# Reordered loads around the two ends of the first stage of an encoder layer

### What does this kernel compute?

```python
rq, rk, rv, rg, sq, sk, sv = in_proj(xp, pos, w_in)            # 1024 -> 2816 columns
o_ret, s_fin = retention_prompt(rq, rk, rv)                    # 4 heads of 128
mix = concat([retention_out(o_ret, rg, gn_w),                  # group norm and gate
              swa_prompt(sq, sk, sv, sinks)])                  # 8 query heads, 2 kv heads, window of 3 chunks of 64
x = layer_norm(ALPHA * x + einsum('btm,md->btd', mix, w_out), ln1_w, ln1_b)
h = jnp.square(jax.nn.relu(einsum('btd,df->btf', x, w_up)))    # 1024 -> 4096
y = layer_norm(ALPHA * x + einsum('btf,fd->btd', h, w_down), ln2_w, ln2_b)
```

### What does the change do?

- The output weights are asked for by GpSimd, behind the input weights, instead of by SyncE behind the first transposes.
- SyncE's first transfers come in another order: the first transpose of x ahead of the tables, the sample mask in a transfer of its own, the first transposes ahead of the first residual rows, the third transpose of x ahead of the loop, the layer norm's vectors at the end of step 0.
- A piece of up weights is 256 columns of all 1024 rows instead of 256 rows of all 1024 columns, and TensorE waits for a piece at every second chunk of columns.
- The first group's down weights are asked for after the first stage's loop; the later groups' weights are spread over several units.
- Block 1 of x1T has a buffer that overlaps none of the first stage's, so that 7 x1 tiles instead of 4 are transposed in the loop; to make room, the transposed keys are a ring of 512 columns and two small buffers lie in others.
- Up of unit 1 comes ahead of down of unit 0.

```diff
-UNIT_SEQ = [("down", 0), ("up", 1)]
-for _u in range(2, NU):
+UNIT_SEQ = []
+for _u in range(1, NU):
     UNIT_SEQ += [("up", _u), ("down", _u - 1)]
 UNIT_SEQ.append(("down", NU - 1))
+
+LOAD_AT = {2: (1, 0), 3: (1, 3), 4: (1, 6), 6: (2, 0), 7: (2, 3), 8: (2, 6), 11: (3, 0), 12: (3, 3), 13: (3, 6)}
...
-        x1T = [sb("x1T0", [128, 8, BCOL[0]], BF16)]
+        x1T = [sb("x1T%d" % b, [128, 8, BCOL[b]], BF16) for b in range(2)]
...
-        skT = sb1("skT", [128, SEQ + 64], BF16)
+        skT = sb1("skT", [128, 512], BF16)
...
-        x1T += [sb("x1T%d" % b, [128, 8, BCOL[b]], BF16) for b in range(1, 5)]
+        x1T += [sb("x1T%d" % b, [128, 8, BCOL[b]], BF16) for b in range(2, 5)]
...
-                        if b == 0 and fc == 0 and kc % 2 == 0:
-                            pe.wait_ge(d_wup[bi][kc // 2], use)
-                        ins = pe.matmul(PB[up_bank(fc)][:, 0:ncol], lhsT=wup(bi, kc)[:, fc * 128:(fc + 1) * 128],
+                        if b == 0 and fc % 2 == 0 and kc == 0:
+                            pe.wait_ge(d_wup[bi][fc // 2], use)
+                        ins = pe.matmul(PB[up_bank(fc)][:, 0:ncol], lhsT=wup(bi, fc // 2)[:, kc, fc % 2 * 128:fc % 2 * 128 + 128],
...
-                if 3 <= s < 7:
+                if 3 <= s < 10:
                     x1_cast(X1_ORDER[s - 3])
...
-            for t in BLK[1]:
+            for t in BLK[2]:
                 x1_cast(t)
...
-                    if u <= 3 and fc < len(BLK[u + 1]):
+                    if 2 <= u <= 3 and fc < len(BLK[u + 1]):
                         x1_cast(BLK[u + 1][fc])
...
-                pool.dma_start(out=dst.rearrange("p (k e) -> p k e", k=2),
-                               in_=w_up[i * 256:(i + 1) * 256, grp * 1024:(grp + 1) * 1024].rearrange("(k p) e -> p k e", p=128)
-                               ).then_inc(d_wup[bi][i], 16)
+                c0 = grp * 1024 + i * 256
+                pool.dma_start(out=wup(grp % 2, i), in_=w_up[:, c0:c0 + 256].rearrange("(k p) e -> p k e", p=128)
+                               ).then_inc(d_wup[grp % 2][i], 16)
...
                 elif name == "q":
                     load_up(0, 3)
-                    load_down(0, 0)
-                elif name == "k":
-                    load_down(0, 1)
-                    load_down(0, 2)
-                elif name == "v":
-                    load_down(0, 3)
...
+            load_xb(2)
...
+            pool.dma_start(out=yacc[:, 8:12, :], in_=w_out[0:512, :].rearrange("(k p) m -> p k m", p=128)).then_inc(d_wo, 16)
+            for g in range(2):
+                pool.dma_start(out=yacc[64 * g:64 * g + 64, 12:16, :],
+                               in_=w_out[512 + g * 256:768 + g * 256, :].rearrange("(r d) m -> d r m", d=64)).then_inc(d_wo, 16)
...
                 mix(s)
-                if s == NS - 2:
-                    first_weights("v")
+            load_down(0, 0)
+            load_down(0, 1)
...
             ln_rstd(NS - 2)
+            load_down(0, 2)
+            load_down(0, 3)
...
-            for i in range(4):
-                load_up(1, i)
-            for i in range(4):
-                load_down(1, i)
             for u in range(1, NU):
                 for fc in range(8):
                     square(u, fc)
-                    if u in (6, 11):
-                        grp = 2 if u == 6 else 3
-                        if fc == 0:
+                    if u in LOAD_AT and fc % 3 == 0 and LOAD_AT[u][1] + fc // 3 < 8:
+                        grp, i = LOAD_AT[u][0], LOAD_AT[u][1] + fc // 3
+                        if i == 0 and grp >= 2:
                             pool.wait_ge(p_dn, DN0[u - 1])
...
             load_rtab(0)
+            x_transpose(0)
             sp.dma_start(out=ctab[:, :], in_=ctab_d).then_inc(d_ctab, 16)
             sp.dma_start(out=snk[:, :], in_=sinks).then_inc(d_sink, 16)
             sp.dma_start(out=snk_s[:, :], in_=sinks_s).then_inc(d_sink, 16)
-            x_transpose(0)
             load_rtab(1)
+            sp.wait_ge(d_ck, 16)
+            for b in range(2):
+                sp.dma_start_transpose(out=kS[:, b, 0:128].unsqueeze(1), in_=ckb[:, b, :]).then_inc(d_ckT, 16)
+            sp.dma_start(out=cm_s, in_=cms_d).then_inc(d_cms, 16)
             for b in range(2):
                 sp.dma_start(out=S_s[b][:, :, :], in_=st_in[b].rearrange("h d e -> d h e")).then_inc(d_st[b], 16)
+            sq_transposes(0)
+            x_transpose(1)
+            qk_transpose(0)
             load_x(0)
             load_x(1)
...
-            sp.dma_start(out=yacc[:, 8:12, :], in_=w_out[0:512, :].rearrange("(k p) m -> p k m", p=128)).then_inc(d_wo, 16)
...
+            x_transpose(2)
             for s in range(NS + 1):
...
-                if 4 <= s < 8:
+                if 4 <= s < 11:
                     x1_transpose(X1_ORDER[s - 4])
```

More of the change, by code:

```diff
@@ L26 @@
 _off = 0
-for _n, _w in [("cm", 512), ("cm_s", 256), ("dv", 4), ("dv_s", 4), ("epsg", 4), ("epsg_s", 4), ("gc", 4), ("gc_s", 4),
+for _n, _w in [("cm", 512), ("dv", 4), ("dv_s", 4), ("epsg", 4), ("epsg_s", 4), ("gc", 4), ("gc_s", 4),
                ("nhalf", 4), ("epsl", 1)]:
@@ L69, in make_tables @@
     cms = (valid[:, None] & valid[None, :] & (b_of[:, None] == b_of[None, :]) & (i_loc[None, :] >= i_loc[:, None]))
-    put("cm_s", cms.astype(np.float64)[:, None, :] * np.exp(-16.0 * lg)[None, :, None])
+    cm_s = np.zeros((64, 4, 64))
+    cm_s[:] = cms.astype(np.float64)[:, None, :] * np.exp(-16.0 * lg)[None, :, None]
     put("dv", 128.0 ** -0.5 * np.exp(lg[None, :] * (127.0 - p[:, None])))
@@ L78, in make_tables @@
     put("epsl", np.full((128, 1), LN_EPS / ALPHA ** 2))
-    return tab.astype(np.float32), rt.astype(np.float32)
+    return tab.astype(np.float32), rt.astype(np.float32), cm_s.reshape(64, 256).astype(np.float32)
 COLS = {"sq": (2048, 2560), "skv": (2560, 2816), "q": (0, 512), "k": (512, 1024), "v": (1024, 1536), "g": (1536, 2048)}
@@ L168, in build_nc @@
     rtab_d = din("rtab", [NT, 128, RTW])
+    cms_d = din("cms", [64, 256])
     y_p = dout("y_p", [SEQ, D])
@@ L203, in build_nc @@
         nmr = sb("nmr", [128, 1], F32)
-        lst4 = sb("lst4", [128, 4, 2, 6], F32)
         lmv4 = sb("lmv4", [128, 4, 2], F32)
@@ L274, in build_nc @@
         swaT = [sb1("swaT%d" % i, [128, 512], BF16) for i in range(2)]
-        skf = sb1("skf", [128, 128], F32)
-        svf = sb1("svf", [128, 128], F32)
+        skf = x1bf[0][:, 0:256].bitcast(F32)
+        svf = x1bf[0][:, 256:512].bitcast(F32)
         y6, y7 = yacc[:, 6, :], yacc[:, 7, :]
@@ L284, in build_nc @@
         ckb = y7[:, 512:640].bitcast(BF16).rearrange("p (b e) -> p b e", b=2)
+        cm_s = y7[0:64, 640:896]
         osT = swaT[1][:, 0:128]
@@ L290, in build_nc @@
         hT = [sb("hT%d" % i, [128, 8, 512], BF16) for i in range(2)]
-        x1T += [sb("x1T%d" % b, [128, 8, BCOL[b]], BF16) for b in range(1, 5)]
+        x1T += [sb("x1T%d" % b, [128, 8, BCOL[b]], BF16) for b in range(2, 5)]
         wsp = sb("wsp", [128, 2048], BF16)
-        d_ctab, d_gn, d_ln1, d_ln2, d_sink, d_xc = (sem(n) for n in ("d_ctab", "d_gn", "d_ln1", "d_ln2", "d_sink", "d_xc"))
+        lst4 = sb("lst4", [128, 4, 2, 6], F32)
+        d_ctab, d_cms, d_gn, d_ln1, d_ln2, d_sink, d_xc = (sem(n) for n in ("d_ctab", "d_cms", "d_gn", "d_ln1", "d_ln2", "d_sink", "d_xc"))
         d_win = {n: sem("d_win_" + n) for n in GROUPS}
@@ L339, in n_PT, with wup @@
             return 16 * (s + 1 if cc == 0 else s)
-        def wup(bi, kc):
+        def wup(bi, i):
             if bi == 0:
[L343 to L346, removed]
+                p = WA[:, i * 2048:(i + 1) * 2048]
+            elif i < 3:
+                p = WA[:, 16384 + i * 2048:16384 + (i + 1) * 2048]
+            else:
+                p = wsp[:, :]
+            return p.rearrange("p (k e) -> p k e", k=8)
         def wdn(bi, fc):
@@ L462, in swa_scores @@
                 nk = key_chunks(s, cc)
-                k1 = (2 * (s - 1) + cc + 1) * 64
+                c0 = 2 * (s - 1) + cc + 1 - nk
+                wrap = 8 - c0 % 8
+                runs = [(0, nk)] if wrap >= nk else [(0, wrap), (wrap, nk)]
                 for hf in range(2):
@@ L466, in swa_scores @@
                         gs = slice(64 * g, 64 * g + 64)
-                        ins = pe.matmul(PB[B_SWA[g]][:, hf * 256:hf * 256 + nk * 64],
-                                        lhsT=sqT[p][gs, cc * 256 + hf * 128:cc * 256 + hf * 128 + 128], rhs=skT[gs, k1 - nk * 64:k1],
-                                        start=True, stop=True)
+                        for k0, k1 in runs:
+                            o = (c0 + k0) % 8 * 64
+                            ins = pe.matmul(PB[B_SWA[g]][:, hf * 256 + k0 * 64:hf * 256 + k1 * 64],
+                                            lhsT=sqT[p][gs, cc * 256 + hf * 128:cc * 256 + hf * 128 + 128],
+                                            rhs=skT[gs, o:o + (k1 - k0) * 64], start=True, stop=True)
                 ins.then_inc(p_ss, 1)
@@ L632, in skv_copies @@
```

(43 more changed lines are left out.)

### What did one profiled run look like?

How to read it: one execution, slowest core, us unless ns; L and a number is a source line. 1 busy time by engine, 2 the same in 40 slices (tenths; PEclk the granted TensorE clock), 3 DMA queues, 4 the chain that set the end, 5 groups by cost and what they waited for, 6 DMA issues and landing times.

```text
span 942.0 us, 14222 instructions; the slowest of 8 cores (933.9 to 942.0 us)
## 1 busy us (share of the span) xinstructions
PE 752.8 (80%) x4248; PEld 366.1 (39%) x4248; DVE 431.1 (46%) x949; ACT 256.3 (27%) x578; POOL 434.6 (46%) x518
## 2 busy tenths in 40 slices
PE   1362987788887887378489999999999999988990
PEld 0120443334434433133144455554555545544430
DVE  0121788868888888323001122221222212377786
ACT  0024335434343434121143211112111121133312
POOL 6031366755667568365142325223252232255555
PEclk9996999999999999688689999999999999999995
DMA  9999656768666757813923005600065000011113
GB/s 140 173 202 182 124 105 112 126 114 138 132 119 116 141 107 124 152 29 71 180 47 90 1 1 70 109 1 1 1 90 90 1 1 1 1 67 61 57 45 134
DMA packets 139306, 81.44 MB, mean 86 GB/s; under 512 B 111840, under 2 KB 123072, under 8 KB 139232
## 3 DMA queue, kind: packets, MB, share of 16 engines
q1 hardware_dynamic: 121072, 53.59, 27.7%
q0 software_dynamic: 18160, 26.94, 19.6%
HBM read 71.50 MB, written 9.47 MB: 86 GB/s over the span
## 4 chain that ended last, share of the span: by engine, by line
PE 59%; DMA 13%; issue 9%; DVE 8%; POOL 5%; SPq 4%; ACT 2%; DVEq 0%; POOLq 0%; ACTq 0%
PE pb L552 21%; PE pb L570 21%; PE pb L372 12%; DMA WA<-w_in 5%; DMA x1T<-x1bf 3%; DMA PT<-P 3%; PE pb L525 1%; DMA xT<-xb 1%; SPq L1381 1%; DVE on L933 1%; POOL qk_tm L1081 1%; DVE yacc L944 1%; DVE lst L982 1%; DVE rB L821 1%; DVE rA L819 1%
## 5 line engine op out<-in xcount | busy, mean ns | idle before, releaser
L1281 POOL TENSOR_TENSOR hT<-hr 128x384 bf16<-128x384 bf16 (+2 forms) x160 | 156.6, 983 | 283.4 <-ACT hr L724 273.7
L372 PE MATMUL pb<-WA,xT 128*128 128x512 bf16 (+3 forms) x816 | 188.5, 380 | 82.2 <-DMA xT<-xb 38.0
L552 PE MATMUL pb<-x1T,WA 128*128 128x384 bf16 (+2 forms) x1120 | 218.4, 346 | 27.1 <-ACT hr L724 13.5
L724 ACT ACTIVATE hr<-pb 128x384 bf16<-128x384 f32 (+2 forms) x160 | 82.1, 517 | 352.3 <-PE pb L552 336.4
L973 DVE TENSOR_TENSOR yacc<-yacc,pb 128x512 f32<-128x512 f32 (+1 forms) x102 | 69.4, 686 | 199.1 <-PE pb L570 199.0
L552 PEld LDWEIGHTS pb<-x1T,WA 128*128 128x128 bf16 x1120 | 110.5, 99 | 123.0 <-issue 38.9
L372 PEld LDWEIGHTS pb<-WA,xT 128*128 128x128 bf16 (+1 forms) x816 | 78.5, 103 | 168.4 <-issue 106.6
L570 PE MATMUL pb<-WB,hT 128*128 128x512 bf16 (+1 forms) x544 | 119.4, 379 | 3.5 <-DVE yacc L973 3.5
L570 PE MATMUL pb<-WA,hT 128*128 128x512 bf16 (+1 forms) x544 | 119.3, 379 | 0.0
L570 PEld LDWEIGHTS pb<-WB,hT 128*128 128x128 bf16 (+1 forms) x544 | 52.9, 98 | 67.9 <-issue 5.3
L570 PEld LDWEIGHTS pb<-WA,hT 128*128 128x128 bf16 (+1 forms) x544 | 53.1, 98 | 63.9 <-issue 0.8
(11 more groups left out here) (123 smaller groups left out, 747.0 us busy)
## 6 DMA issues: line engine op xcount, KB each, us to landing
yacc<-xp SPq DMA_DIRECT2D x16, 512.0 KB, 5.0
y_p<-yacc SPq DMA_DIRECT2D x16, 512.0 KB, 2.6
WA<-w_up POOLq DMA_DIRECT2D x14, 512.0 KB, 8.9
WA<-w_in POOLq DMA_DIRECT2D x5, 1024.0 KB, 34.5
xb<-xp POOLq DMA_DIRECT2D x16, 256.0 KB, 5.1
WA<-w_down POOLq DMA_DIRECT2D x8, 512.0 KB, 14.2
WB<-w_down POOLq DMA_DIRECT2D x8, 512.0 KB, 16.5
yacc<-w_out SPq DMA_DIRECT2D x1, 2048.0 KB, 15.5
```

The source lines that it names most:

```text
L372: ins = pe.matmul(PB[BANK[name]][0:R, 0:c1 - c0], lhsT=xT[s % 2][:, kc, 0:R], rhs=w_in_sb(name)[:, kc, :], start=(kc == 0), stop=(kc == 7))
L552: ins = pe.matmul(PB[up_bank(fc)][:, 0:ncol], lhsT=wup(bi, kc)[:, fc * 128:(fc + 1) * 128], rhs=x1T[b][:, kc, :], start=(kc == 0), stop=(k ...
L724: act.activation(hr[n % 2][:, 0:ncol], PB[up_bank(fc)][:, 0:ncol], AF.Relu).then_inc(a_hr, 1)
L1281: TT(hT[u % 2][:, fc, 0:ncol], hr[n % 2][:, 0:ncol], hr[n % 2][:, 0:ncol], op=ALU.mult).then_inc(g_hT, 1)
```

### What were the times without the change?

| | before |
|---|---|
| median of 3 runs | 943.17 us |
| lowest, highest | 941.95, 943.86 us |
| the profiled execution | 943.53 us, span 942.0 us on the slowest core |
| spans of the 8 cores | 933.9 to 942.0 us |
| TensorE matmul busy | 752.8 us (80%) |
| VectorE busy | 431.1 us (46%) |
| ScalarE busy | 256.3 us (27%) |
| GpSimd busy | 434.6 us (46%) |

### What happened to the run time?

The kernel needs nearly the same time, 0.45% less.

| | before | changed |
|---|---|---|
| median of 12 runs each | 943.44 us | 939.38 us |
| ratio, 95% interval | | 0.9955, 0.9935 to 0.9975 |
| the profiled execution | 943.53 us, span 942.0 us | 936.63 us, span 934.8 us |
| spans of the 8 cores | 933.9 to 942.0 us | 924.8 to 934.8 us |

The ratio leaves disturbed runs out. The kernel is faster, by 4.1 us on the medians; 24 us were forecast.

The account below looks back on a forecast made before the run. TensorE was taken to bound the kernel only where its operands arrive in time. 943.2 - 8 (start) - 6 (end of first stage) - 12 (seam) + 2 (added casts, split key windows) = 919 us, range 905 to 936.

Parts of the forecast that it names:

- the start: Up to 100 us: with output weights on GpSimd's queue, SyncE's first transposes get out sooner; 8 us gained of 14.7 missing.
- the seam: Where the second block's transposes share DMA engines with the next group's weights: TensorE's 13.49 and 5.08 us waits go; 12 us gained.
- The end of the stage: First stage, 300 to 400 us: down weights, half of those loaded amid the transposes, come later; 6 us gained of 15.3 missing.
- the transposes pass: At the beginning: SyncE's sliding-window transposes, 3.89 and 4.76 us, no longer queue behind the output weights; part of the 8 us.
- those loads spread over later units, that goes: Second block: x1 blocks 0 and 1 transposed in the first stage and later weight loads end TensorE's waits; 12 of 18.6 us.
- What was given back: First stage: three more casts and key windows split in two cost about 2 us.
- the strongest way to the other side: Up weights in short column runs land late, lengthening the first stage's end; the beginning gains nothing; about 950 us; slower: 0.07.

### Why was the prediction wrong?

**The main cause.** The kernel got 4.1 us faster because one part gains 9 to 12 us and another gives back 5 to 7 us. Asking for the first group's down weights after the first stage, put into the kernel before by itself, gave a ratio of 0.9872 to that kernel (932.9 us against 942.8); taken out of the changed kernel, it turned 0.9955 into 1.0047 (948.0 us). The column pieces of the up weights cost 5 to 7 us: with row pieces the otherwise changed kernel stands at 0.9878 instead of 0.9955. The rest, meant for the start and the seam, sums to nothing: 0.9878 with it and 0.9872 without it.

**The end of the stage: right in kind, mis-sized.** The forecast was 6 us, since the down weights, half of the weights loaded amid the last transposes, would leave. It was 11.0 us (33.8 to 22.8 us from the output projection of step 14 to the first up unit). With the four down pieces out of the way, TensorE's wait for the transposed softmax weights fell from 13.90 to 5.38 us. The term that was too small is that 6 us: the forecast took TensorE to lack 15.3 us of busy time from 300 to 400 us and counted less than half, because half of the bytes stayed. But the wait hung on one transpose late in that step, which took 18.2 us to land and 9.3 us in the changed kernel; of the pieces asked for in the 30 us before TensorE went on, four were down weights and two up weights.

**The start: 8 us forecast, 1.4 us later measured.** The prediction took the output weights off SyncE's queue so that the first transposes would no longer stand behind them. The step that failed is "the transposes pass". They passed in SyncE's queue, but were in flight together with the same weights, now on GpSimd's queue: the first transpose of queries and keys took 15.95 us, and TensorE waited 7.0 us for it. The scaling of the output weights by ScalarE, once hidden under the wait for x, came out behind it: 5.9 us more. The prediction had named the DMA engines' share of 1.03 and the scaling, and still booked 8 of the 14.7 us of busy time that TensorE lacked from 75 to 100 us. Two runs took a wait away there and gained nothing. With the output weights asked for by SyncE again, that transpose's wait is gone, another of 13.6 us stands in its place, and the first output projection comes 4.0 us later. With the scaling moved behind the next step's copies, its 5.9 us wait is gone and 9.62 us behind the next small transpose stand there, with the first output projection at 103.8 us against 103.7 us. The Trainium skill says this of queues, in "DMA: Bandwidth & Descriptors", section "Issuing engines are not separate DMA queues": transfers started by different engines run on the same 16 DMA engines and interleave. The trace agrees: the transpose that took 15.95 us ran beside output weights of another queue, which took 41.9 to 49.7 us to land. That bytes alone set the end of this stretch was not measured by taking bytes away.

**The seam: 12 us forecast, 1.8 us lost.** The prediction had TensorE wait 13.49 and 5.08 us because block 1's transposes shared the DMA engines with the second group's weights. The step that failed is "those loads spread over later units, that goes". The loads were spread over units 2 to 4, and blocks 3 and 4 are cast and transposed in units 2 and 3. The first wait went (13.49 us); the collision moved one unit on, where a cast waited 5.80 and 3.79 us for its buffer and TensorE 5.47, 3.46 and 0.87 us behind it. The other half is a wait of 8.80 us at the second up unit: 2.9 us of it for the last layer norm, which the prediction had named, and 5.4 us for three casts that stand ahead of the first ReLU on ScalarE, which it had not (no run here moved them). Together these stops are as long as the two before, 18.6 us. With the second group's weights asked for in unit 4 alone, past the last x1 transpose, units 0 to 3 took 94.9 instead of 108.2 us (106.4 us before the change) and the ratio was 0.9807. The 12 us were there to be had, by another time for the loads: shorter stops, and after them matmuls at a granted clock of 1.00 where it had been 0.59.

**What was given back: 2 us forecast, more measured.** Whether the added casts and split key windows cost their 2 us isn't shown: the steps up to the output projection of step 14 took 1.0 us more, less than the 1.4 us by which two kernels alike up to there differed at the start. The column pieces' cost, the one large loss, stood in the prediction only as the strongest way to the other side, with no term in the sum. Its mechanism held (short runs that keep the DMA engines busy beside the transposes) at 5 to 7 us, where that scenario's 950 us need about 17 us more at the end of the stage (943 + 2 - 12 + 17). The step in which the first pieces are loaded took 22.5 us with column pieces and 20.3 us with row pieces.

In sum: -8, -6, -12 and +2 us were forecast; +1.4, -11.0, +1.8 and +1.7 us (the stage's steps and the rest) were measured on the mean core, -6.1 us in all in one execution of each kernel; the medians of the slowest core differ by 4.1 us.

### What carries over to other kernels?

When a small transfer on the critical path is late, ask what else is in the DMA engines in those microseconds, and not only what stands before it in its queue: another queue, or another place in the program, moves the wait unless the large transfer leaves the stretch. Place big prefetches by the last small transfer that they could meet (here unit 4, past the last transpose of x1, was worth 13 us against units 2 to 4), and test the parts of a bundled change one by one, since here one part alone beat the whole. To see whether a wait left or only moved, compare when each core starts the same later piece of work, not busy time in fixed windows.

### What had not been expected of the hardware

Loads of the same size in pieces of the same size, but with runs a quarter as long, took 23.6% instead of 22.1% of the DMA engines' time on the mean of the 8 cores, and cost the kernel 5 to 7 us. Only 2.2 us of that lie in the step where the first pieces are loaded; where the rest goes was not isolated. Here a stop of TensorE cost more than its length: 24 matmuls of 384 columns took 6.67 us at a granted clock of 0.59 after 5.47 us of idling, and 4.06 us at 1.00 after 1.34 us, so the longer stop cost 2.6 us more behind it. A clock of 1.00 is the upper level, 2.4 GHz; 0.59 over the stretch means that most of it ran at the lower one, 1.2 GHz.
